# Core 0 owns 120 tokens and the other cores 56: blocks 4 and 5 serve two layers, and some gathered rows are left out

## The chip, the cores and the metric

The kernel runs on all 8 cores of one Trainium2 chip as one program; only the data differ from core to core, and no core waits for another. The metric is the device time in microseconds of the slowest core. A core has five engines, each with its own queue of instructions in a fixed order: PE (TensorE, matmuls), DVE (VectorE), ACT (ScalarE), POOL (GpSimd, which here issues the gathers) and SP (SyncE, which issues the plain loads). They meet through semaphores.

## The reference

A decoder of two layers over 512 tokens of width 1024, in float32. Layer 0 mixes tokens by differential attention (causal, over all tokens), layer 1 by attention over a window of 128 tokens with learned sinks. After each mixer comes a PEER layer: each token's query is scored against two sets of 128 keys in each of 8 heads, the 16 best of either set are combined to 256 candidates, and the 16 best of those name experts, a row of `u` and a row of `v` each.

```python
s1, i1 = lax.top_k(sc[:, :, 0], K)
s2, i2 = lax.top_k(sc[:, :, 1], K)
cand = (s1[..., :, None] + s2[..., None, :]).reshape(Tb, PK_HEADS, K * K)
...
u = u_emb[eidx]
hval = jax.nn.gelu(jnp.einsum('thkd,td->thk', u, xb, ...), approximate=False)
w = (g * hval).astype(xb.dtype)
return jnp.einsum('thk,thkd->td', w, v_emb[eidx])
```

Each token so reads 8 x 16 = 128 rows of `u` and 128 of `v`, 4 KB each, which share nothing with the next token's. Each half layer ends in `x = LayerNorm(alpha * x + f(x))`.

## The kernel before

**Tiling.** Each core owns 64 tokens. Since the layer-1 window reaches 128 tokens back, a core computes layer 0 for 192 tokens (6 blocks of 32, numbers 0 to 5) and layer 1 for its own 64 (blocks 6 and 7). Rows 0 to 127 of the 192 live in `xA` (the halo, which layer 1 needs as keys only), the last 64 in `xB`.

**Lead-in.** SP loads x and the layer-0 weights, ACT and DVE split them in a high and a low part, PE projects keys, queries and values of all 512 slots. In this part the attention of block 0 and part of block 1 is done too. It ends when the first experts of block 0 are chosen.

**The 256 steps.** From then on the kernel is a loop over 8 blocks x 32 steps. In a block the 128 partitions are 4 quarters of 32 tokens; quarter q handles heads 2q and 2q + 1, and step k handles expert k of these 32 (2 heads x 16 experts). One step is a gather of 128 rows of 8 KB (`u` and `v` side by side, L533, from the list `eidx`) into one of 6 `ring` slots, the dot product with the token on DVE (`dot`, L1331), gelu and weight on ACT (`weigh`, L1067 and L1071), and four matmuls that add the weighted `v` into PSUM (`sum_experts`, L737). POOL may issue gather s when PE has finished step s - 6 (ring slot free) and the indices of its half block are written: `idx_ready`, 16 gathers for each half (hh = 0, 1).

**What sets the order of the rest.** All other work stands between the steps: after step k of block m each engine runs the stages that its plan lists there, in that order, on its one queue. Such stages are `scores`, `maxima`, `exps`, `combine`, `values` (attention of layer 0), `first_queries` (PEER queries of layer 0), `route` (choice of experts: on DVE six parts for each half block, of which part 4 writes `eidx`, L1272), and for layer 1 `norm_rows`, `turn`, `keys_values`, `queries`, `window_scores`, `window`, `window_values`, `output`, `add_window`, `moments`, `norm`, `route_queries`. `join_sums` (ACT, L1099) and `add_sums` (DVE, L1405) take a block's finished sums. Before, rules such as `own_block_plan` give these positions. The first indices of blocks 1 to 7 are written after steps 30, 52, 76, 104, 136, 188 and 220. Layer 1's own block 6 begins with the sums of block 4, and block 7 with those of block 5.

**Loads in the loop.** SP loads the layer-1 weights when the buffers of layer 0 are free: `sw_w` (5 MB, L369) after the last attention values, small tensors (L373), `wo1` (4 MB, L375) and the PEER query weights `wq` (4 MB, L377). Gain and shift of each layer norm come in rows (`vectors`, L326), broadcast to the partitions that the norm runs on.

## Time and profile before

| | us |
|---|---|
| median of 3 runs (lowest, highest) | 1072.66 (1069.92, 1081.89) |
| the profiled execution | 1078.8 |
| span of its slowest core, core 1 | 1077.0 |
| spans of the other cores | 1061.7 to 1073.1 |
| first gather issued, first dot product (core 1) | 178.5, 186.1 |
| first dot products of blocks 1 to 7 (core 1) | 297.6, 406.3, 507.1, 653.4, 754.7, 862.3, 972.1 |
| last dot product begins | 1064.0 |

The profiled execution took 1078.8 us, 1.8 above its slowest core's span and 6.1 above the median. Times in the rows are microseconds from the start of core 1's span. "Idle before" is the time in which the engine stood still just before the instruction, with the one that released it; a wait for two semaphores is put down to the one that came last by the profile, and a row that names an engine which had long been done means another.

### The profile page before, as it was taken

What the parts mean: (1) busy time and instruction counts of PE and PEld (TensorE: products, weight loads), DVE (VectorE), ACT (ScalarE), POOL (GpSimd) and SP (SyncE); (2) the same over time, 40 slices, a digit from 0 to 9 for tenths busy, and PEclk for the clock granted to TensorE, in tenths of its full rate; (3) what the DMA queues carried; (4) which work ended last, traced back from release to release, by engine and by line L of the source; (5) the groups of instructions that cost most, each with busy time, mean ns of one, the idle gap of its engine ahead of it and who ended that gap; (6) DMA issues with size and microseconds to landing.
All of it is one profiled execution on the core that took longest, in us unless ns stands there. A gap on an engine that the chain in (4) does not pass through costs nothing.

```text
span 1077.0 us, 13675 instructions; the slowest of 8 cores (1061.7 to 1077.0 us)
## 1 busy us (share of the span) xinstructions
PE 552.0 (51%) x4994; PEld 267.0 (25%) x4994; DVE 659.2 (61%) x1597; ACT 431.4 (40%) x1019; POOL 295.1 (27%) x263
## 2 busy tenths in 40 slices
PE   4898963356335555446345113373566356733332
PEld 3786741112112112113112000030333023310000
DVE  3656236666687786886476125864665875678344
ACT  3665324354536536455325112152433343343222
POOL 0000002332323343233223114334423332233440
PEclk9899985567566666567566555565666666665555
DMA  6449602999699999999999999999999899889994
GB/s 186 145 133 291 205 30 78 314 334 330 232 305 338 301 337 332 321 343 303 340 327 341 318 335 337 340 335 331 341 335 310 309 324 344 280 293 324 339 340 200
DMA packets 45475, 312.34 MB, mean 290 GB/s; under 512 B 5464, under 2 KB 6360, under 8 KB 11488
## 3 DMA queue, kind: packets, MB, share of 16 engines
q0 software_dynamic: 36864, 268.45, 74.3%
q1 hardware_dynamic: 8544, 43.02, 12.9%
q8 instruction: 39, 0.64, 0.2%
q14 instruction: 28, 0.23, 0.1%
HBM read 311.19 MB, written 0.26 MB: 289 GB/s over the span
## 4 chain that ended last, share of the span: by engine, by line
DMA 34%; PE 25%; DVE 25%; ACT 11%; issue 4%; POOL 1%; SPq 0%; POOLq 0%; ACTq 0%; DVEq 0%
DMA ring<-in_pk_uv,ew_eidx 32%; DVE ring L1331 8%; PE accA L737 6%; DMA da_w<-in_da_w 3%; ACT ew_by_token L1099 2%; ACT ew_gelu L1067 2%; ACT ew_diag L1071 1%; PE accB L691 1%; PE cb L651 1%; PE cb L858 1%; DVE ew_stats L1411 1%; PE cb L869 1%; ACT L1067 1%; POOL ring L533 1%; ACT L963 1%
## 5 line engine op out<-in xcount | busy, mean ns | idle before, releaser
L533 POOL DMA_INDIRECT ring<-in_pk_uv,ew_eidx x256 | 294.3, 1149 | 757.9 <-PE accA L737 562.0
L737 PE MATMUL accA<-ring,ew_diag 128*32 128x256 f32 x2048 | 247.4, 574 | 463.9 <-ACT ew_diag L1071 460.4
L1331 DVE SCALAR_TENSOR_TENSOR ring<-ring,ew_xrep 128x1024 f32<-128x1024 f32 x256 | 310.0, 1223 | 212.8 <-DMA ring<-in_pk_uv,ew_eidx 211.0
L1067 ACT ACTIVATE ew_gelu<-sel,ew_h 128x32 f32<-128x32 f32 x256 | 81.8, 320 | 424.4 <-DVE ring L1331 420.1
L737 PEld LDWEIGHTS accA<-ring,ew_diag 128*32 128x32 f32 x2048 | 53.9, 134 | 628.0 <-ACT ew_diag L1071 578.4
L1071 ACT ACTIVATE ew_diag<-ew_gelu,ew_gates 128x32 f32<-128x32 f32 x256 | 82.3, 321 | 9.2
L1339 DVE TENSOR_TENSOR da_whl<-da_w,da_whl 128x1024 fp32r<-128x1024 f32 x24 | 29.3, 1221 | 20.5 <-ACT da_whl L937 20.5
L1099 ACT ACTIVATE ew_by_token<-cb 32x256 f32<-32x256 f32 x48 | 18.0, 375 | 44.5 <-PE cb L651 17.9
L937 ACT ACTIVATE da_whl<-da_w 128x1024 fp32r<-128x1024 f32 x24 | 25.3, 1059 | 25.3 <-DMA da_w<-in_da_w 25.0
L1067 ACT ACT_TABLE_LOAD x27 | 34.6, 1283 | 0.5
L691 PE MATMUL accB<-ew_wq,ew_xTb 128*32 128x256 f32 x384 | 32.6, 500 | 0.5 <-ACT ew_xTb L1021 0.5
L570 PE MATMUL accA<-da_xh,da_whl 128*128 128x512 f32 (+1 forms) x64 | 23.7, 370 | 17.4 <-DVE da_xl L1522 13.8
L651 PE MATMUL cb<-da_wo,da_oT 128*32 128x256 f32 x384 | 28.6, 461 | 0.4 <-ACT da_oT L1003 0.4
L1405 DVE SCALAR_TENSOR_TENSOR ew_xB<-ew_xB,ew_by_token 32x1024 f32<-32x1024 f32 x8 | 9.7, 1213 | 23.4 <-ACT ew_by_token L1099 23.4
L571 PE MATMUL accA<-da_xl,da_whl 128*128 128x512 f32 (+1 forms) x64 | 23.1, 361 | 0.0
L572 PE MATMUL accA<-da_xh,da_whl 128*128 128x512 f32 (+1 forms) x64 | 22.9, 358 | 0.0
L1213 DVE MAX8 ew_top<-ew_sc 128x8 f32<-128x128 f32 x32 | 7.8, 284 | 24.5 <-ACT ew_sc L1042 24.5
L570 PE MATMUL accB<-da_xh,da_whl 128*128 128x512 f32 (+1 forms) x64 | 21.4, 335 | 0.3 <-DVE da_whl L1339 0.3
L572 PE MATMUL accB<-da_xh,da_whl 128*128 128x512 f32 (+1 forms) x64 | 21.2, 332 | 0.0
L571 PE MATMUL accB<-da_xl,da_whl 128*128 128x512 f32 (+1 forms) x64 | 21.2, 332 | 0.0
L1331 DVE DVE_READ_ACCUMULATOR ring<-ring,ew_xrep 128x1 f32 x256 | 20.8, 81 | 0.0
L1361 DVE TENSOR_TENSOR cb<-cb,da_pad 128x1024 f32<-128x1024 f32 (+1 forms) x12 | 13.7, 1141 | 11.5 <-PE cb L611 11.5
(232 smaller groups left out, 998.1 us busy)
## 6 DMA issues: line engine op xcount, KB each, us to landing
da_w<-in_da_w SPq DMA_DIRECT2D x24, 512.0 KB, 4.9
ew_sw_w<-in_sw_w SPq DMA_DIRECT2D x1, 5120.0 KB, 24.8
da_wo<-in_da_w_o SPq DMA_DIRECT2D x4, 1024.0 KB, 9.8
ring<-in_pk_uv,ew_eidx POOLq DMA_INDIRECT x256
ew_wo<-in_sw_w_o SPq DMA_DIRECT2D x1, 4096.0 KB, 39.3
ew_wq<-in_pk_wq SPq DMA_DIRECT2D x1, 4096.0 KB, 45.8
ew_wq<-in_pk_wq SPq DMA_DIRECT2D x1, 3072.0 KB, 13.4
da_x_stage<-in_x_t SPq DMA_DIRECT2D x4, 512.0 KB, 9.7
```

What stands on the lines that cost most here:

```text
L533: pool.indirect_dma_start(out=ring[s % RING], out_offset=None, in_=a[f"pk_uv{int(m >= BLOCKS0)}"], in_offset=bass.IndirectOffsetOnAxis(ap= ...
L570: pe.matmul(part, whl[:, slot, 0, cols], xh[:, c, toks], start=(c == 0), stop=False)
L571: pe.matmul(part, whl[:, slot, 0, cols], xl[:, c, toks], start=False, stop=False)
L572: last = pe.matmul(part, whl[:, slot, 1, cols], xh[:, c, toks], start=False, stop=(c == C - 1))
L651: last = pe.matmul(bank[quad], oT0[:, c], wo[:, c, cols], start=(c == 0), stop=(c == HEADS - 1))
L691: last = pe.matmul(accB[quad, 1, 0:D // QUARTERS], xTb[:, c], wq[:, c, cols], start=(c == 0), stop=(c == C - 1))
L737: pe.matmul(accA[quad, m % 2, 0:D // QUARTERS], diag[:, s % 4], ring[s % RING][:, D:][:, cols], start=(k == 0), stop=(k == STEPS - 1)).the ...
L1067: act.activation(spread[:, s % 4], sel[:], ACT.Gelu, scale=h[:, m % 2, at]).then_inc(gelu_done, 1)
L1071: act.activation(diag[:, s % 4], spread[:, s % 4], ACT.Copy, scale=gates[:, m % 2].rearrange("p a b -> p (a b)")[:, at]).then_inc(diag_rea ...
L1099: last = act.activation(by_token[part, cols], bank[quad, 0:D // QUARTERS], ACT.Copy)
L1331: dve.scalar_tensor_tensor(out=u, in0=u, scalar=1.0, in1=xrep[:, b], op0=ALU.mult, op1=ALU.mult, accum_out=h[:, b, k:k + 1]).then_inc(dot_ ...
L1339: dve.tensor_tensor(whl[:, g % SLOTS, 1], w[:, g % W_RING], whl[:, g % SLOTS, 0].bitcast(F32), ALU.subtract).then_inc(wl_ready, 1)
```

## The change

**Tokens.** Core 0 owns 120 tokens, the other seven 56 each. The number of blocks stays 8 on every core. Core 0 has no halo: its blocks 0 to 3 are layer 0 of its 120 tokens, blocks 4 to 7 layer 1 of them. The others do layer 0 for 184 tokens in blocks 0 to 5 and layer 1 for 56 in blocks 6 and 7. So blocks 4 and 5 are layer 0 on seven cores and layer 1 on core 0. One program does both: every core computes both candidates for these blocks (the layer-0 mix, and the layer-1 window attention of tokens 0 to 63 of its rows) and blends them with factors of 0 and 1, `first_core` and `others` (new stages `fade` and `offer` on ACT, `choose` on DVE). The window attention now runs four times instead of twice, the first two times over 64 keys.

**Rows left out.** 120 and 184 are no multiples of 32: block 3 on all cores has 24 new tokens, and so has block 6. The 8 slots that are over in each quarter get indices past the end of the table, and the gather has a bounds check that leaves such rows unread: 32 of 128 rows, in 64 of 256 gathers. In these two blocks the dot product writes its product to PSUM (`products`) instead of over the gathered row, and each waits for the one before it.

**Tables and order.** `u` and `v` of both layers are one table, and the offset of the layer is added when `eidx` is written. A table `BETWEEN` says what stands after each of the 256 steps, engine by engine. On DVE `maxima` uses one fused add-and-maximum for each of the two maps in place of an add, a maximum and a scaling, and `route` handles both key sets with one set of instructions, so that it has five parts of which part 3 writes `eidx`. The first indices of blocks 1 to 7 now follow steps 27, 46, 83, 122, 152, 188 and 218. All of layer 0's gain rows of layer norm 2 come in one load for 128 partitions (`ln2_0`, 2 x 512 KB); `norm_rows` is gone.

```diff
 LAMBDA_INIT = 0.8 - 0.6 * math.exp(0.0)
-OWN = T // CORES
 WINDOW = 128
+FIRST_OWN = 120
+OWN = (T - FIRST_OWN) // (CORES - 1)
 Q = OWN + WINDOW
 Q0 = T - Q
+KEYS = 192
 PH = 8
 NK = 128
...
 QUARTERS = P // TB
 HH = PH // QUARTERS
 STEPS = HH * K
-BLOCKS0 = Q // TB
-BLOCKS = BLOCKS0 + OWN // TB
-A_BLOCKS = WINDOW // TB
+BLOCKS0 = 6
+BLOCKS = 8
+A_BLOCKS = 4
+FIRST_SLOT = [Q0, Q0 + 32, Q0 + 64, Q0 + 96, T - 64, T - 32]
+PARTIAL = (3, 6)
 RING = 6
...
@@ -52,7 +56,132 @@
 W_RING = 2
-LN2_0, LN1_1, LN2_1, SW_BO = 0, 2, 4, 6
+AFTER = P + TB
+BETWEEN = {
...
+        93: [("turn_exps", 0)], 95: [("window_values", 0), ("turn_output", 0)],
+        98: [("output", 0, 0), ("output", 0, 1)], 105: [("queries", 1, 0)], 106: [("queries", 1, 1)],
+        108: [("turn", 1), ("route_queries", 0, 0)], 109: [("route_queries", 0, 1)], 111: [("turn_route_queries", 0)],
...
@@ -367,148 +508,56 @@
             sp.wait_ge(av0_done, UNITS * BLOCKS0)
             sp.dma_start(sw_w[:], a["sw_w"]).then_inc(sw_w_loaded, 16)
+            sp.wait_ge(sc_done, QUARTERS * A_BLOCKS)
+            sp.dma_start(keys[:], a["keys_mid"]).then_inc(keys_loaded, 16)
+            sp.wait_ge(op0_done, QUARTERS * BLOCKS0)
+            sp.dma_start(wo1[:], a["sw_w_o"]).then_inc(wo1_loaded, 16)
             sp.wait_ge(x0_ready, BLOCKS0)
-            for dst, name in ((rows, "rows"), (cos, "cos_q"), (sin, "sin_q"), (bias, "sw_b"), (sinks, "sw_sinks"),
-                              (masks, "mask_1")):
+            vectors("ln2_0", slice(0, P), ln2_0_loaded)
+            for dst, name in ((cos, "cos_q"), (sin, "sin_q"), (bias, "sw_b"), (sinks, "sw_sinks"),
+                              (masks_a, "mask_a"), (masks_b, "mask_b"), (bo, "sw_bo")):
                 sp.dma_start(dst[:], a[name]).then_inc(w1_loaded, 16)
             sp.dma_start(bv[:], a["sw_bv"].partition_broadcast(P)).then_inc(w1_loaded, 16)
-            sp.dma_start(wo1[:], a["sw_w_o"]).then_inc(wo1_loaded, 16)
             sp.wait_ge(rq0_tok_done, QUARTERS * BLOCKS0)
             sp.dma_start(wq[:], a["pk_wq"][1]).then_inc(wq1_loaded, 16)
-            vectors(norm_of(0, 0))
-            vectors(norm_of(1, 0))
...
+            normed("halo", 0)
+            vectors("ln1_1", HALVES[0], ln1_1_loaded[0])
+            normed("mixed", 0)
+            vectors("ln_mid", QUAD[0], mid_loaded[0])
+            normed("halo", 1)
+            vectors("ln1_1", HALVES[1], ln1_1_loaded[1])
+            normed("mixed", 1)
+            vectors("ln_mid", QUAD[1], mid_loaded[1])
             sp.wait_ge(sc_done, QUARTERS * BLOCKS0)
             sp.dma_start(keys[:], a["pk_keys"][1]).then_inc(keys_loaded, 16)
-            for j in range(2):
-                sp.wait_ge(x_ready, norm_of(j, 0) + 1)
...
-                sp.wait_ge(x_ready, norm_of(j, 2) + 1)
-                sp.dma_start(out[own_rows[j]], xB[own_rows[j]]).then_inc(stored, 16)
-            sp.wait_ge(stored, 32)
-        W1_LOADED = 112
...
                     pool.indirect_dma_start(
-                        out=ring[s % RING], out_offset=None, in_=a[f"pk_uv{int(m >= BLOCKS0)}"],
-                        in_offset=bass.IndirectOffsetOnAxis(ap=eidx[:, m % 2, k:k + 1], axis=0)
+                        out=ring[s % RING], out_offset=None, in_=a["pk_uv"],
+                        in_offset=bass.IndirectOffsetOnAxis(ap=eidx[:, m % 2, k:k + 1], axis=0),
+                        bounds_check=DEPTH * NK * NK - 1, oob_is_err=False
                     ).then_inc(got[s % RING], 16)
...
-                    own.link(dve.tensor_tensor(eq, rank[:, half].unsqueeze(2).broadcast_to([P, K, K]),
-                                               iota_rank[:].unsqueeze(1).broadcast_to([P, K, K]), ALU.is_equal))
-                    own.link(dve.tensor_tensor(eq, eq, idf[:, half, hh].unsqueeze(1).broadcast_to([P, K, K]),
+                elif part == 3:
+                    own.link(dve.tensor_tensor(equal, rank[:].unsqueeze(3).broadcast_to([P, 2, K, K]),
+                                               iota_rank[:].unsqueeze(1).unsqueeze(1).broadcast_to([P, 2, K, K]),
+                                               ALU.is_equal))
+                    own.link(dve.tensor_tensor(equal, equal, idf[:, :, hh].unsqueeze(2).broadcast_to([P, 2, K, K]),
                                                ALU.mult))
-                    own.link(dve.tensor_reduce(eij[:, half], eq, AX.X, ALU.add))
-                    if half == 0:
-                        return
+                    own.link(dve.tensor_reduce(eij[:], equal, AX.X, ALU.add))
                     own.link(dve.scalar_tensor_tensor(out=eidf[:], in0=eij[:, 0], scalar=float(NK), in1=eij[:, 1],
...
+                    dve.tensor_scalar(eidx[:, b, ks], eidf[:], offsets[:, m:m + 1], None, ALU.add).then_inc(idx_ready, 1)
...
-                dve.scalar_tensor_tensor(out=u, in0=u, scalar=1.0, in1=xrep[:, b], op0=ALU.mult, op1=ALU.mult,
+                if m in PARTIAL:
+                    dve.wait_ge(dot_done, s)
+                    if k == 0:
+                        dve.wait_ge(mid_tok_out, 2)
+                        if m > A_BLOCKS:
+                            dve.wait_ge(k_raw_ready, 2)
+                    u_times_x = products
+                else:
+                    u_times_x = u
+                dve.scalar_tensor_tensor(out=u_times_x, in0=u, scalar=1.0, in1=xrep[:, b], op0=ALU.mult, op1=ALU.mult,
                                          accum_out=h[:, b, k:k + 1]).then_inc(dot_done, 1)
...
                 dve.wait_ge(s0_done, s + 1)
-                own.link(dve.tensor_tensor(cb[:, 0:2, 0:L], cb[:, 0:2, 0:L],
-                                           pad[:, 0:L].unsqueeze(1).broadcast_to([P, 2, L]), ALU.add))
-                at = P - TB - (Q0 + b * TB - (L - P))
-                own.link(dve.tensor_tensor(cb[:, 0:2, L - P:L], cb[:, 0:2, L - P:L],
-                                           after[:, at:at + P].unsqueeze(1).broadcast_to([P, 2, P]), ALU.add))
-                own.link(dve.tensor_reduce(nmax0[:, s % 2], cb[:, 0:2, 0:L], AX.X, ALU.max, negate=True))
-                dve.tensor_scalar(nmax0[:, s % 2], nmax0[:, s % 2], SCALE, None, ALU.mult).then_inc(nmax0_ready, 1)
+                at = P - (FIRST_SLOT[b] - (L - AFTER))
+                own.link(dve.tensor_tensor(cb[:, 0:2, L - AFTER:L], cb[:, 0:2, L - AFTER:L],
+                                           after[:, at:at + AFTER].unsqueeze(1).broadcast_to([P, 2, AFTER]), ALU.add))
+                for r in range(2):
+                    dve.tensor_tensor_reduce(out=cb[:, r, 0:L], in0=cb[:, r, 0:L], in1=pad[:, 0:L], scale=-SCALE,
+                                             scalar=-NEG, op0=ALU.add, op1=ALU.min,
+                                             accum_out=nmax0[:, s % 2, r:r + 1]).then_inc(nmax0_ready, 1)
             def combine(s):
...
                 dve.wait_ge(op_out, j + 1)
-                add_up(xB, own_rows[j])
+                add_up(*mixed_rows(j))
+            def choose(j):
+                if j < 2:
+                    dve.wait_ge(faded, j + 1)
+                    dve.scalar_tensor_tensor(out=xB[QUAD[j]], in0=xA[QUAD[j]], scalar=first_core[QUAD[j]],
+                                             in1=xB[QUAD[j]], op0=ALU.mult, op1=ALU.add).then_inc(chosen, 1)
+                else:
+                    dve.wait_ge(offered, j - 1)
+                    dve.wait_ge(rq_out, j - 1)
+                    old = QUAD[j - 2]
+                    dve.scalar_tensor_tensor(out=xB[QUAD[j]], in0=xB[old], scalar=others[old], in1=by_token[old],
+                                             op0=ALU.mult, op1=ALU.add).then_inc(chosen, 1)
...
+                if kind != "halo":
+                    dve.wait_ge(x_ready, n + 1)
             def keys_values(n):
-                part, cols = (slice(0, P), slice(0, P)) if n == 0 else (
-                    own_rows[n - 1], slice(WINDOW + (n - 1) * TB, WINDOW + n * TB))
+                part, cols = KEY_ROWS[n], KEY_COLS[n]
                 M = part.stop - part.start
                 dve.wait_ge(kv_done, n + 1)
-                dve.tensor_tensor(v1[part, int(n > 0)], cb[part, 3, 0:P], bv[part], ALU.add).then_inc(v_ready, 1)
+                bank = accB[:, 0, 0:P] if n == 1 else cb[:, 3, 0:P]
...
+        seen &= known[None] & ((place[key_slots][None] >= 0) | (place[query_slots][:, None] < 0))
+        near = np.tile(np.where(seen, 0.0, NEG).astype(np.float32).reshape(4, TB, KEYS), (1, 4, 1)).transpose(1, 0, 2)
+        mine["mask_a"], mine["mask_b"] = near[:, 0:2, 0:2 * TB], near[:, 2:4]
+        mine["keys_mid"] = a["pk_keys"][int(first)]
+        mine["ln_mid"] = a["ln2_1" if first else "ln2_0"]
+        mine["first_core"], mine["others"] = (np.full((P, 1), v, np.float32) for v in (first, not first))
+        offsets = np.zeros((TB, BLOCKS), np.float32)
+        offsets[:, 4 if first else 6:] = NK * NK
+        gone = slice(FIRST_OWN - 3 * TB, TB)
+        offsets[gone, 3] = DEPTH * NK * NK
+        offsets[gone if first else slice(0, 2 * TB - OWN), 6] = DEPTH * NK * NK
+        mine["offsets"] = np.tile(offsets, (QUARTERS, 1))
```

Three places of the order, each row an instruction with its line, what it writes and reads, its size and the semaphores that it waits for.

DVE before, from step 29 to the first indices of block 1 (`ew_scratch` holds the comparison of ranks, `ew_eij` the two halves of the index):

```order
L1331 SCALAR_TENSOR_TENSOR ring,ew_h<-ring,ew_xrep 128x1024 [waits ew_got5,ew_dve_step]
L1258 TENSOR_TENSOR ew_scratch<-ew_rank,iota_rank 128x256 [waits ew_dve_step]
L1260 TENSOR_TENSOR ew_scratch<-ew_scratch,ew_idf 128x256 [waits ew_dve_step]
L1262 TENSOR_REDUCE ew_eij<-ew_scratch 128x16 [waits ew_dve_step]
L1331 SCALAR_TENSOR_TENSOR ring,ew_h<-ring,ew_xrep 128x1024 [waits ew_got0,ew_dve_step]
L1258 TENSOR_TENSOR ew_scratch<-ew_rank,iota_rank 128x256
L1260 TENSOR_TENSOR ew_scratch<-ew_scratch,ew_idf 128x256 [waits ew_dve_step]
L1262 TENSOR_REDUCE ew_eij<-ew_scratch 128x16 [waits ew_dve_step]
L1265 SCALAR_TENSOR_TENSOR ew_eidf<-ew_eij 128x16 [waits ew_dve_step]
L1272 CAST ew_eidx<-ew_eidf 128x16 [waits ew_dve_step]
```

DVE in the changed kernel, from step 27 to the same indices:

```order
L1449 SCALAR_TENSOR_TENSOR ring,ew_h<-ring,ew_xrep 128x1024 [waits ew_got3,ew_dve_step]
L1368 TENSOR_TENSOR ew_scratch<-ew_rank,iota_rank 128x512
L1371 TENSOR_TENSOR ew_scratch<-ew_scratch,ew_idf 128x512 [waits ew_dve_step]
L1373 TENSOR_REDUCE ew_eij<-ew_scratch 128x32 [waits ew_dve_step]
L1374 SCALAR_TENSOR_TENSOR ew_eidf<-ew_eij 128x16 [waits ew_dve_step]
L1381 TENSOR_SCALAR ew_eidx<-ew_eidf,ew_offsets 128x16 [waits ew_dve_step]
```

The six instructions on 256 elements are three on 512, and they stand three steps earlier; the offset is added where the cast was.

SP before, the large loads of layer 1 and what the SP queue waits for ahead of each (five small tensors between `ew_cos` and `ew_wo` are left out here):

```order
L369 DMA ew_sw_w<-in_sw_w 128x10240 [waits ew_av0_done]
L373 DMA ew_gain<-in_rows 8x1024 [waits ew_x0_ready]
L373 DMA ew_cos<-in_cos_q 128x192
L375 DMA ew_wo<-in_sw_w_o 128x8192
L377 DMA ew_wq<-in_pk_wq 128x8192 [waits ew_rq0_tok_done]
```

SP in the changed kernel, the same stretch (the eight small tensors ahead of `ew_wq` are left out):

```order
L510 DMA ew_sw_w<-in_sw_w 128x10240 [waits ew_av0_done]
L512 DMA ew_keys<-in_keys_mid 128x1024 [waits ew_sc_done]
L514 DMA ew_wo<-in_sw_w_o 128x8192 [waits ew_op0_done]
L466 DMA ew_gain<-in_ln_0 128x1024 [waits ew_x0_ready]
L466 DMA ew_shift<-in_ln_0 128x1024
L522 DMA ew_wq<-in_pk_wq 128x8192 [waits ew_rq0_tok_done]
```

`ew_wo` (wo1) now goes ahead of the gain and shift rows, and these are 128 partitions wide; a second table of keys (`keys_mid`) is new.

DVE in the changed kernel at step 89, where layer 1 begins (`ew_xB` is the last of layer 0's first norms, `ew_xA` with 64 partitions the first halo norm):

```order
L1449 SCALAR_TENSOR_TENSOR ring,ew_h<-ring,ew_xrep 128x1024 [waits ew_got5]
L1544 RECIPROCAL ew_rstd<-ew_std 32x1 [waits ew_rows0_loaded,ew_std0_ready]
L1545 SCALAR_TENSOR_TENSOR ew_xB<-ew_xB,ew_mv,ew_gain 32x1024
L1547 SCALAR_TENSOR_TENSOR ew_xB<-ew_xB,ew_rstd,ew_shift 32x1024 [waits ew_dve_step]
L1529 BN_STATS ew_stats<-ew_xA 64x6 x2
L1531 BN_AGGR ew_mv<-ew_stats 64x2 [waits ew_dve_step]
L1532 TENSOR_SCALAR ew_var<-ew_mv 64x1 [waits ew_dve_step]
L1544 RECIPROCAL ew_rstd<-ew_std 64x1 [waits ew_ln2_0_loaded,ew_std_ready]
L1545 SCALAR_TENSOR_TENSOR ew_xA<-ew_xA,ew_mv,ew_gain 64x1024
L1547 SCALAR_TENSOR_TENSOR ew_xA<-ew_xA,ew_rstd,ew_shift 64x1024 [waits ew_dve_step]
L1449 SCALAR_TENSOR_TENSOR ring,ew_h<-ring,ew_xrep 128x1024 [waits ew_got0]
```

Before, the first norm of the halo stood after step 144, in block 4. Now it stands after step 89 in block 2, right behind the norm that SP waits for (`ew_x0_ready`) before it issues the gain rows.

## Rows read from the trace of the kernel before

**Rows 1.** Cores: span and mean granted TensorE clock, slowest core.

```profile
core 1: 1077.0 us, clock 0.654
```

**Rows 2.** The page: DMA share in 40 slices; queues: packets, MB, share of 16 engines.

```profile
DMA  6449602999699999999999999999999899889994
q0 software_dynamic: 36864, 268.45, 74.3%
q1 hardware_dynamic: 8544, 43.02, 12.9%
```

**Rows 3.** Windows, blocks 0 to 7: us; busy PE, PEld, DVE, ACT, POOL; PEclk; DMA share; GB/s.

```profile
186.10:297.60 111.50, 52.06 (x567) 18.77 (x567) 73.24 (x186) 51.84 (x123) 35.52 (x32) 0.61 0.92 302
297.60:406.30 108.70, 53.34 (x610) 20.54 (x610) 89.55 (x234) 51.48 (x120) 34.95 (x31) 0.67 0.99 319
406.30:507.10 100.80, 55.58 (x650) 23.52 (x654) 76.96 (x191) 55.12 (x128) 32.15 (x30) 0.65 0.98 326
507.10:653.40 146.30, 50.51 (x506) 18.34 (x494) 64.98 (x165) 40.63 (x106) 38.56 (x35) 0.57 0.99 332
653.40:754.70 101.30, 46.86 (x338) 15.10 (x338) 65.81 (x171) 32.01 (x84) 40.21 (x32) 0.55 1.00 336
754.70:862.30 107.60, 57.95 (x584) 27.41 (x580) 70.83 (x179) 42.59 (x111) 36.96 (x32) 0.64 0.97 324
862.30:972.10 109.80, 60.04 (x588) 28.05 (x588) 75.51 (x199) 44.46 (x114) 33.89 (x32) 0.64 0.91 310
972.10:1064.00 91.90, 33.88 (x256) 6.46 (x256) 47.34 (x91) 24.83 (x72) 36.05 (x27) 0.50 0.98 342
```

**Rows 4.** Waits of DVE, blocks 0, 3, 4, 6 in turn: total us, times, longest.

```profile
DVE ring L1331 <- DMA ring<-in_pk_uv,ew_eidx: 36.3, 21, 6.1
DVE ring L1331 <- DMA ring<-in_pk_uv,ew_eidx: 73.2, 22, 14.0
DVE ring L1331 <- DMA ring<-in_pk_uv,ew_eidx: 34.5, 23, 2.4
DVE ring L1331 <- DMA ring<-in_pk_uv,ew_eidx: 3.5, 2, 2.0
```

**Rows 5.** Windows near the end of core 1, columns as in rows 3.

```profile
1040.00:1045.00 5.00, 1.58 (x16) 0.40 (x16) 1.30 (x4) 1.29 (x4) 1.81 (x2) 0.50 1.00 341
1055.00:1060.00 5.00, 2.16 (x16) 0.40 (x16) 2.53 (x5) 1.28 (x4) 0.00 (x0) 0.50 1.01 428
```

**Rows 6.** Timeline of POOL, first gather of blocks 1, 6, 7: start, us, [idle before].

```profile
289.56 1.67 POOL L533 DMA_INDIRECT ring<-in_pk_uv,ew_eidx  x1 [15.63 <-PE accA L737]
852.77 0.94 POOL L533 DMA_INDIRECT ring<-in_pk_uv,ew_eidx  x1 [10.37 <-PE accA L737]
962.60 0.93 POOL L533 DMA_INDIRECT ring<-in_pk_uv,ew_eidx  x1 [9.78 <-PE accA L737]
```

**Rows 7.** Timeline: first and last piece of the chain to block 7.

```profile
864.34 1.53 ACT L1099 ACTIVATE ew_by_token<-accA 32x256 f32<-32x256 f32 x4
962.16 0.17 DVE L1272 CAST ew_eidx<-ew_eidf 128x16 uint32<-128x16 f32 x1
```

**Rows 8.** Groups of DVE by form: busy us, mean ns; idle before.

```profile
L1361 DVE TENSOR_TENSOR cb<-cb,da_pad 128x1024 f32<-128x1024 f32 x8 | 9.8, 1231 | 9.1 <-PE cb L611 9.0
L1364 DVE TENSOR_TENSOR cb<-cb,da_after 128x256 f32<-128x256 f32 x8 | 3.5, 432 | 0.3
L1366 DVE TENSOR_REDUCE da_nmax<-cb 128x2 f32<-128x1024 f32 x8 | 9.8, 1224 | 0.3
L1405 DVE SCALAR_TENSOR_TENSOR ew_xB<-ew_xB,ew_by_token 32x1024 f32<-32x1024 f32 x8 | 9.7, 1213 | 23.4 <-ACT ew_by_token L1099 23.4
```

**Rows 9.** DMA issues from the page: KB each, us to landing.

```profile
ew_sw_w<-in_sw_w SPq DMA_DIRECT2D x1, 5120.0 KB, 24.8
ew_wo<-in_sw_w_o SPq DMA_DIRECT2D x1, 4096.0 KB, 39.3
```

**Rows 10.** The gather's instruction on POOL: ns min/median/max.

```profile
L533 POOL DMA_INDIRECT ring<-in_pk_uv,ew_eidx x256: 932/938/1987, 178.5 to 1051.8; - x128
```

612 lines of the change are left out of this document (357 added, 255 removed).

## The prediction

> **What bounds the kernel now.** I read the cores first: core 1 is the slowest, at a mean clock of 0.654 [rows 1], and all that follows is core 1. Next the page's slices: from the first gathers on, the DMA row stands at 9 almost throughout, and the gather queue alone takes 74.3% of the span [rows 2]. That is 0.743 x 1077.0 / 256 = 3.13 us of all 16 DMA engines for one gather of 128 rows. 32 such gathers are 100 us, so I cut the loop at the first dot product of each block [rows 3]. Blocks 2 and 4 take 100.8 and 101.3, the floor. Block 3 takes 146.3, since layer 1's weights come in there (332 GB/s, share 0.99). Blocks 0, 5 and 6 take 111.5, 107.6 and 109.8, with DMA shares of 0.92, 0.97 and 0.91.
>
> Full DMA engines are not yet the bound: a queue stays busy while another engine sets the pace. So the next view is what DVE waits for. Of block 4 it stood 34.5 us for a gather to land, in block 3 73.2, in block 0 36.3, but in block 6 only 3.5 of 109.8 [rows 4]. Blocks 3, 4 and 7 wait for data; block 6 does not. There the bound is a chain. POOL's gaps show it: before the first gathers of blocks 1, 6 and 7 it stood 15.63, 10.37 and 9.78 us [rows 6], while about 3 us are usual, for the indices came late. The chain to block 7 begins with the sums of block 5 at 864.34 and ends with the indices at 962.16 [rows 7]: 98 us in which PE, ACT and DVE hand each other layer 1 of the block.
>
> **The change part by part**, against the profiled 1078.8.
>
> *Lead-in.* One unit of layer-0 attention had an add (1231 ns), a masked add (432), a maximum (1224) and a tiny scaling. By the first two rows, 768 elements cost 799 ns, 1.04 each [rows 8]. The masked add on 320 elements is then 0.50 us, and each fused operation on 512 about 0.70, if it runs at the speed of an add: 1.9 us for 2.9. Fused operations are in no row; from half price (a gain of 0.7 more) to double (a loss of 0.4) the total over 12 units is -20 to +5 us of DVE time, mostly beside the gathers. Few units stand on the way to the first gather, and block 1's units grow from 384 to 512 columns: -1.
>
> *Block 0 to 1.* POOL stood 15.63 before gather 32, whose indices followed step 30, though the slot was free after step 26. They now follow step 27. Three steps are up to 9.4 us; the DMA share of 0.92 says that only 0.08 x 111.5 = 9 were lost: -7.
>
> *Block 1.* DVE is busy 89.55 of 108.7 [rows 3]; four fused units give 4 back, and some routing moves to blocks 0 and 2, where DVE has room. The DMA share is 0.99 already: -2.
>
> *Blocks 2 and 3.* They took 247.1 together. In block 3 each gather reads 96 rows. Its price is in no row. It cannot be above 3.13 us, unless the check itself costs. Below, the bound is the speed of one DMA engine: at the end of core 1, whose span is the longest by 4 us and more, the engines moved 428 GB/s at share 1.01, where they moved 341 at share 1.00 shortly before [rows 5]. If rows are dealt out in groups and the left-out ones spare 4 of 16 engines wholly, 12 engines move 0.786 MB at 428 x 12/16 = 321 GB/s: 2.45 us. Rows 5 also hint why full gathers are slower than that: the cores take bandwidth from each other, and the last one is alone. All cores are light in the same blocks, so I take 2.65, nearer to the lower end: 32 x 0.48 = -15, between 0 and -22. The Trainium skill speaks against the change here (DMA: Bandwidth & Descriptors, The descriptor swizzle): engine 8 x (partition >> 6) + ((partition >> 2) & 7) serves a partition, so that slots 24 to 31 of every quarter belong to engines 6, 7, 14 and 15, and the other twelve keep their full eight rows. By the rule with an unchanged pace the -15 would be 0; no row names an engine, and the case is the first rival below.
>
> More is loaded ahead of block 4: the second keys (0.5 MB), gain rows for 128 and 64 partitions (1.6 instead of 0.5), the first middle rows (0.3), small ones (0.2), less the last keys (0.5), which move behind: 1.6 MB at 332 GB/s, +5. These loads stand in SP's queue behind wo1, and DVE waits for the gain rows at step 89. `ew_sw_w` landed 24.8 us after issue and `ew_wo` 39.3 [rows 9]; issued after steps 75 and 83, wo1 may still be on its way at 89. I cost this stall at +2: wo1, gain rows and wq are some 10 MB, 30 us in which the DMA engines do work that must be done anyway. Without that cover it is 10 to 25 us. The six full slots then wait on DVE.
>
> *Bounds check on POOL.* The gather's instruction takes 938 ns, at most 1987 [rows 10]. Even at 1987 it is under 2.65: nothing. It would bind from 3.3 times its median.
>
> *Block 4.* The second half of the halo (64 rows), the window attention of 32 tokens, two norms and a blend (`choose`, an operation like L1405's 1213 ns [rows 8]) fall here: some 15 us of DVE on top of 65.81 [rows 3], and the waits of PE and ACT for each other that block 6 shows. DVE's 34.5 us of waiting cover it mostly. The indices come after step 122 instead of 104, where the slot is free after 122; block 5's come after 152, free after 154: +3.
>
> *Block 5.* As before, with one blend more and the same position of its chain (188): +1.
>
> *Block 6.* Its gathers are light too, but DVE waited only 3.5 us for them. The chain decides, and it holds one blend more (1.2) and two dot products less (2.6, since the indices follow step 218, not 220). The dot product that writes PSUM is in no row; on 1024 elements the add in PSUM takes 1231 ns and the one in SBUF 1213 [rows 8], so it costs nothing, and its wait for its predecessor at most the 0.1 us of a hand-over, 3 in the block, which I put in the range. In all -3, between -8 and +3.
>
> *Block 7 and the tail*: full gathers, the same norms, 0.
>
> Sum: -1 -7 -2 -15 +5 +2 +3 +1 -3 = -17. The profiled execution would be 1062; it stood 6.1 above the median, so I take the same step from 1072.66: **1055 us**. Its own range is 1043 to 1067.
>
> **The rivals.**
>
> *The left-out rows save nothing.* If the engines that keep rows keep all their rows, and their pace stays what it is, a gather ends no sooner: 3.13. For it: a gather is done when its slowest engine is. Against it: the rise to 428 GB/s once neighbours stop. Then the -15 goes, and 1 us of block 6: 1055 + 16 = 1071, no change.
>
> *Bytes alone count.* If the pace is that of the bytes, a light gather takes 3.13 x 0.75 = 2.35. Blocks 2 and 3 give 25 instead of 15, and if in block 6 the chain finds shorter queues, 2 more: 1055 - 12 = 1043. For it: shares of 0.99 at only 336 GB/s [rows 3]. Against it: 12 engines would need 334 GB/s, above 321. The Trainium skill (DMA: Bandwidth & Descriptors, Where 436 GB/s comes from) takes some 358 GB/s of HBM for each core as the bound, which would be 2.2 us for a light gather; no row here reaches that rate while all cores run.
>
> *Slower: layer 1's chain sets the pace of blocks 3 to 5 as well.* Before, only blocks 5 and 6 carried it; now blocks 2 to 6 do. The place is DVE's and PE's queue between steps 89 and 154. Each block's dot products stand behind stages that wait for another engine, as in block 6. If block 4 then takes block 6's 109.8 and 5 us of added DVE work, it costs 14 where I have 3, block 5 costs 7 instead of 1, block 6 +5 instead of -3, and the chain eats block 3's light gathers (-15 to 0): 1055 + 11 + 6 + 8 + 15 = 1095. It decides where the chain from step 89 to 122 is longer than the steps there: 7 x 3.13 + 26 x 2.65 + 25 for loads = 116 us. It was 98 [rows 7], to which the gain rows' wait comes; it needs 18 us of that. Half of it would give 1075.
>
> **Chances.** Forecast 0.44; no saving from rows 0.24; bytes 0.17; chain 0.13; that the order of some stage undoes it elsewhere 0.02. A measurement of this kernel tells about 1%, 10.7 us, from no change. Of the forecast's 0.44 some 0.38 lie below 1062, with the bytes' 0.17 and a little of the no-saving case 0.57 faster; 0.27 within 1%; 0.16 slower. The range: 1078 takes in the no-saving case with its loads dearer and half the chain's cost, 1030 the bytes' case with the boundary and the fused operations at their best.
>
> **What would show it.** Gather queue: 1/16 fewer megabytes, 251.7. Block 3's gathers 2.65 us apart once wq has landed. POOL's gap before gather 32 near 6 us, not 15.63. Block 4 near 104, DVE waiting under 20 us for gathers. Block 6 near 107 with DVE waiting for almost none. A wait of DVE for the gain rows (`ew_rstd` after a load) near step 89 of 5 to 20 us. I am wrong if light gathers take 3 us, if block 4 or 5 exceeds 110, or if POOL's instruction has grown.

## The result and the profile after

The changed kernel took 1062.69 us in the median of 4 runs (1056.44 to 1074.05), the kernel before 1074.2 in the runs beside it. The ratio is 0.9863, with a 95% interval from 0.9814 to 0.9911: 1.4% faster, where 1.65% (1055 for 1072.66) had been forecast. In the profiled execution cores 4 to 7 ran at a lower granted clock (0.633 to 0.661) than cores 0 to 3 (0.664 to 0.676), so core 1 is read again, with a span of 1051.6 us against 1077.0 in [rows 1], and the terms are compared on cores 0 to 3.

The windows of blocks 0 to 7 on core 1, cut at the first dot products as in [rows 3]: us; busy PE, PEld, DVE, ACT, POOL; PEclk; DMA share; GB/s.

```profile
183.80:288.00 104.20, 61.54 (x676) 24.91 (x680) 77.49 (x216) 57.50 (x132) 34.82 (x32) 0.63 0.99 329
288.00:389.30 101.30, 58.75 (x694) 25.17 (x687) 81.05 (x208) 60.23 (x138) 42.44 (x33) 0.65 0.99 331
389.30:553.70 164.40, 64.37 (x777) 31.83 (x776) 86.35 (x218) 64.83 (x148) 34.95 (x32) 0.66 0.92 307
553.70:642.60 88.90, 49.32 (x547) 19.82 (x546) 63.41 (x149) 36.84 (x98) 39.11 (x33) 0.63 0.77 298
642.60:744.80 102.20, 51.95 (x528) 21.68 (x528) 79.95 (x198) 44.37 (x115) 41.05 (x33) 0.62 0.99 335
744.80:848.40 103.60, 55.59 (x596) 27.17 (x596) 72.57 (x176) 46.84 (x116) 37.39 (x32) 0.65 0.95 327
848.40:946.70 98.30, 57.71 (x596) 27.59 (x596) 78.78 (x196) 43.09 (x112) 36.39 (x31) 0.64 0.72 270
946.70:1038.50 91.80, 33.52 (x248) 6.27 (x248) 47.18 (x85) 23.68 (x69) 33.19 (x27) 0.50 0.97 331
```

The long block is now block 2, with 164.4 us, and no longer block 3: nearly all loads of layer 1 (16.3 MB) fall into it. It is also the block whose DMA share fell (0.92 for 0.98). The two light blocks, 3 and 6, show shares of 0.77 and 0.72, near 12/16. The mean periods over cores 0 to 3, against the forecast's terms:

| | before | after | difference | forecast |
|---|---|---|---|---|
| first dot product | 184.7 | 183.4 | -1.3 | -1 |
| block 0 | 108.2 | 103.9 | -4.3 | -7 |
| block 1 | 107.6 | 100.3 | -7.3 | -2 |
| blocks 2 and 3 | 245.5 | 254.3 | +8.8 | -8 |
| block 4 | 101.5 | 103.0 | +1.5 | +3 |
| block 5 | 106.4 | 103.3 | -3.1 | +1 |
| block 6 | 108.7 | 98.0 | -10.7 | -3 |
| block 7 | 93.2 | 91.4 | -1.8 | 0 |

The sum is -18.2 where -17 had stood, but out of other terms: blocks 2 and 3 are 17 worse, blocks 1, 5 and 6 are 17 better. It is the mean of four cores in one execution; by the ratio, the time of the slowest core fell by 14.7 us.

A part of some differences is only where the cuts fall. On cores 0 to 3 the DMA queue read the rows of 31.7 gathers during block 0 before and of 32.5 after, and during block 1 of 33.1 and 31.8, because before the ring was nearly empty when block 1 began (gather 32 had waited 15.63 us). At 3.2 us a gather this hides 2.6 us of block 0's gain and adds 3.9 to block 1's. For 32 gathers each, block 0 gained 7.0 us and block 1 3.3, close to the forecast's 7 and 2. In block 5 the same (32.5 and 31.7 gathers) leaves less than 1 of the 3.1 us.

Two readings of the views named in the prediction came as it said. Timeline of POOL, first gather of block 1 (15.63 before in [rows 6]):

```profile
276.78 0.99 POOL L582 DMA_INDIRECT ring<-in_pk_uv,ew_eidx  x1 [6.60 <-DVE ew_eidx L1381]
```

Queues, from the page (packets, MB, share). The left-out rows are packets of 4 bytes, so their number is unchanged, and the 251.68 MB are the 251.7 of the forecast:

```profile
q0 software_dynamic: 36864, 251.68, 67.7%
q1 hardware_dynamic: 9776, 45.52, 13.1%
```

Where blocks 2 and 3 lose their time, the long waits of PE and DVE in block 2 for something other than a gather show (us in total, times, longest):

```profile
PE accB L743 <- ACT ew_xTb L1102: 22.9, 2, 22.5
PE cb L811 <- issue: 17.1, 1, 17.1
DVE ew_rstd L1544 <- DMA ew_shift<-in_ln: 13.5, 1, 13.5
```

There are two stalls. The first is at steps 77 to 81. L743 is `first_queries` of block 4: PE runs it behind step 77, but ACT copies its input (`copy_first`) only behind step 81. `ew_sw_w` was loading from 431 to 448, and DVE waited up to 11.0 us for a gather between these steps, so PE stood 22.5 us, the sums of steps 78 to 81 stood behind it, and POOL had no free slot. The window shows what that cost, 0.19 x 30 = 5.7 us of DMA time:

```profile
467.27 0.99 POOL L582 DMA_INDIRECT ring<-in_pk_uv,ew_eidx  x1 [26.21 <-PE accA L789]
450.00:480.00 30.00, 14.70 (x194) 7.21 (x194) 17.60 (x57) 11.63 (x28) 6.75 (x7) 0.68 0.81 294
```

On every core gather 84 came 22 to 27 us after the one before it. The second stall is at step 89. L811 is `turn`, the first stage of layer 1 on PE. It stands behind step 89, and the sums of steps 90 and on stand behind it. The timeline shows it and the norm that it follows:

```profile
520.72 0.15 DVE L1544 RECIPROCAL ew_rstd<-ew_std 64x1 f32<-64x1 f32 x1 [13.53 <-DMA ew_shift<-in_ln]
522.09 1.28 DVE L1547 SCALAR_TENSOR_TENSOR ew_xA<-ew_xA,ew_rstd,ew_shift 64x1024 f32<-64x1024 f32 x1
529.32 1.08 PE L811 MATMUL cb<-ident,ew_xA 64*128 64x64 f32 x8 [17.10 <-issue]
```

No gather was issued from 505.5 to 536.0, 30.5 us. Windows of that stretch and of the next 27 us:

```profile
505.50:536.00 30.50, 11.56 (x128) 7.77 (x132) 10.05 (x18) 7.21 (x15) 0.99 (x1) 0.64 1.00 325
536.00:563.00 27.00, 15.08 (x156) 8.11 (x152) 16.93 (x48) 13.03 (x39) 7.66 (x6) 0.65 0.61 181
```

In the first stretch the loads keep the DMA engines full, so nothing is lost there. In the second the loads are soon through (the last piece of `wq` begins at 541), gathers are issued only as the stages between `turn` and `window_values` let the sums through (four between 529 and 556), and 0.39 x 27 = 10.5 us of DMA time go unused. So the price of a stall is not the wait itself but how far it reaches beyond its cover.

### The profile page after: what moved, and what is told of

Same layout as the page of the kernel before. It is cut to its first block, busy times and chain, and to the rows that moved or that the text cites. A ratio compares the mean times of both kernels' runs of the same rounds, so it can differ in the third digit from the quotient of the medians.

```text
span 1072.2 us, 15266 instructions; the slowest of 8 cores (1042.3 to 1072.2 us)
## 1 busy us (share of the span) xinstructions
PE 611.9 (57%) x5570; PEld 316.0 (29%) x5570; DVE 676.3 (63%) x1630; ACT 465.2 (43%) x1087; POOL 300.4 (28%) x263
## 3 DMA queue, kind: packets, MB, share of 16 engines
q0 software_dynamic: 36864, 251.68, 67.7%
## 4 chain that ended last, share of the span: by engine, by line
DMA 31%; PE 27%; DVE 20%; ACT 10%; issue 9%; another core or an unknown queue 1%; SPq 1%; POOL 1%; POOLq 0%; DVEq 0%; ACTq 0%
DMA ring<-in_pk_uv,ew_eidx 28%; PE accA L789 6%; DVE ring L1449 5%; PE cb L701 2%; PE cb L932 2%; ACT ew_by_token L1208 2%; DVE accB L1449 2%; ACT ew_gelu L1170 1%; DMA ew_shift<-in_ln 1%; DMA da_x_stage<-in_x_t 1%; ACT L1170 1%; DVE ew_stats L1529 1%; PE cb L948 1%; PE accB L743 1%
## 5 line engine op out<-in xcount | busy, mean ns | idle before, releaser
L582 POOL DMA_INDIRECT ring<-in_pk_uv,ew_eidx x256 | 299.6, 1170 | 747.0 <-PE accA L789 485.5
L789 PE MATMUL accA<-ring,ew_diag 128*32 128x256 f32 x2048 | 237.3, 568 | 295.7 <-ACT ew_diag L1174 287.5
L1449 DVE SCALAR_TENSOR_TENSOR ring<-ring,ew_xrep 128x1024 f32<-128x1024 f32 x192 | 232.4, 1223 | 156.5 <-DMA ring<-in_pk_uv,ew_eidx 155.0
L789 PEld LDWEIGHTS accA<-ring,ew_diag 128*32 128x32 f32 x2048 | 59.4, 136 | 441.7 <-ACT ew_diag L1174 366.1
L1449 DVE SCALAR_TENSOR_TENSOR accB<-ring,ew_xrep 128x1024 f32<-128x1024 f32 x64 | 79.0, 1234 | 36.5 <-DMA ring<-in_pk_uv,ew_eidx 32.4
L743 PE MATMUL accB<-ew_wq,ew_xTb 128*32 128x256 f32 x384 | 34.3, 527 | 20.8 <-ACT ew_xTb L1102 20.3
L1208 ACT ACTIVATE ew_by_token<-cb 32x256 f32<-32x256 f32 x72 | 27.0, 375 | 43.6 <-PE cb L932 11.8
L701 PE MATMUL cb<-da_wo,da_oT 128*32 128x256 f32 x384 | 34.4, 533 | 3.0 <-ACT da_oT L1084 3.0
L620 PE MATMUL accA<-da_xh,da_whl 128*128 128x512 f32 (+1 forms) x64 | 25.8, 403 | 17.4 <-DVE da_xl L1651 15.1
L1018 ACT ACTIVATE da_whl<-da_w 128x1024 fp32r<-128x1024 f32 x24 | 25.3, 1060 | 23.2 <-DMA da_w<-in_da_w 22.9
L743 PEld LDWEIGHTS accB<-ew_wq,ew_xTb 128*32 128x32 f32 x384 | 15.3, 148 | 37.0 <-ACT ew_xTb L1102 20.7
L661 PE MATMUL cb<-da_rot_k,da_rot_q 64*32 64x512 f32 (+1 forms) x192 | 20.0, 814 | 6.4 <-ACT ew_sc L1143 4.2
L948 PE MATMUL cb<-ew_wq,ew_xTb 128*32 128x256 f32 x256 | 22.0, 501 | 1.8 <-ACT ew_xTb L1193 1.8
## 6 DMA issues: line engine op xcount, KB each, us to landing
ew_sw_w<-in_sw_w SPq DMA_DIRECT2D x1, 5120.0 KB, 23.9
```

The lines of the kernel that those rows point to most:

```text
L582: pool.indirect_dma_start(out=ring[s % RING], out_offset=None, in_=a["pk_uv"], in_offset=bass.IndirectOffsetOnAxis(ap=eidx[:, m % 2, k:k + ...
L620: pe.matmul(part, whl[:, slot, 0, cols], xh[:, c, toks], start=(c == 0), stop=False)
L701: last = pe.matmul(bank[quad], oT0[:, c], wo[:, c, cols], start=(c == 0), stop=(c == HEADS - 1))
L743: last = pe.matmul(accB[quad, 1, 0:D // QUARTERS], xTb[:, c], wq[:, c, cols], start=(c == 0), stop=(c == C - 1))
L789: pe.matmul(accA[quad, m % 2, 0:D // QUARTERS], diag[:, s % 4], ring[s % RING][:, D:][:, cols], start=(k == 0), stop=(k == STEPS - 1)).the ...
L948: last = pe.matmul(cb[quad, 2, 0:D // QUARTERS], xTb[:, c], wq[:, c, cols], start=(c == 0 and j > 1), stop=(c == C - 1))
```

## Experiments

Each is the changed kernel with one edit. "Loop" is the time from the first to the last dot product, mean of all eight cores: 872.4 before, 856.3 in the changed kernel, and it varies by some 6 us from one profile to another (blocks 0 to 6 took 765.1 in the changed kernel and 771.6 and 771.2 in two runs that differ from it in block 7 alone); most single blocks vary by 1 to 2. Other block periods are means of all eight cores too: 165.0 for block 2 of the changed kernel, 89.8 for 3, 99.1 for 6, 91.3 for 7 (on cores 0 to 3 alone 164.3, 90.0, 98.0 and 91.4).

### What the left-out rows give

```diff
-        offsets[gone, 3] = DEPTH * NK * NK
-        offsets[gone if first else slice(0, 2 * TB - OWN), 6] = DEPTH * NK * NK
```

> All 128 rows are gathered in blocks 3 and 6 too (the 8 slots that are over read valid rows, whose sums nobody uses); bounds check, product in PSUM and order as they are. If leaving rows out is what makes the light blocks short: block 3 goes from 88.9 us to about 32 x 3.1 = 99, block 6 from 98.3 to 104 to 108, and the whole from 1062.7 to 1073 to 1082. If block 6 owes its 98.3 to the order of its chain alone: block 6 stays within 2 us of 98, and the whole comes to about 1073. If left-out rows save nothing: block 3 stays at 89 to 91 and the whole at 1063 to 1066.

Measured: 1084.64 us, ratio 1.009 (1.0056 to 1.0124); loop 874.9; block 3 102.2, block 6 102.8, block 7 93.0. So the left-out rows give 12.4 us in block 3, 3.7 in block 6, and 18.6 of the loop. The whole is 2.6 us above the expected range. Without the left-out rows the change is slower than the kernel before: its other parts, the check among them, together cost 0.9%. "Nothing is saved" is refuted. Windows of blocks 3 and 6 of this run:

```profile
551.40:653.20 101.80, 53.52 (x547) 20.60 (x546) 63.44 (x149) 36.56 (x98) 39.29 (x33) 0.60 0.96 328
861.80:967.20 105.40, 59.60 (x596) 28.59 (x596) 78.72 (x197) 43.41 (x113) 36.22 (x32) 0.61 0.95 321
```

DVE's work is the same as in the light blocks (63.4 and 78.7); the share rose to 0.96 and 0.95. Block 6 was so not at its chain's limit: DVE waited 15.1 us for gathers in it in the changed kernel, where it had waited 3.5 before [rows 4].

In this run blocks 2 and 3 can be compared with the kernel before, as both read all rows. Windows of core 1 around the two stalls:

```profile
440.00:480.00 40.00, 13.26 (x196) 6.67 (x194) 17.36 (x57) 11.33 (x27) 7.91 (x8) 0.70 0.81 287
530.00:560.00 30.00, 17.75 (x180) 10.15 (x180) 17.02 (x48) 15.85 (x47) 8.63 (x6) 0.67 0.80 261
```

At the first stall 7.6 us of DMA time go unused, at the second 6.0; in the kernel before both blocks stand at 0.98 and 0.99 [rows 3].

### Check and dot product

```diff
-                        in_offset=bass.IndirectOffsetOnAxis(ap=eidx[:, m % 2, k:k + 1], axis=0),
-                        bounds_check=DEPTH * NK * NK - 1, oob_is_err=False
+                        in_offset=bass.IndirectOffsetOnAxis(ap=eidx[:, m % 2, k:k + 1], axis=0)
...
-                if m in PARTIAL:
+                if False:
                     dve.wait_ge(dot_done, s)
...
                     u_times_x = products
                 else:
                     u_times_x = u
```

(and the two lines of the run before that leave out rows)

> All rows are gathered, the gather has no bounds check, and the dot products of blocks 3 and 6 don't wait for each other (their product still goes to PSUM). Against the run with all rows (1084.6, ratio 1.009): if check and wait cost nothing, the same within 3 us, with POOL's gather instruction within 30 ns of its 1170. If the check slows POOL or the descriptors: 5 us or more faster, POOL's instruction under 1100 ns.

The edit does one thing more than is said there: with the branch off, the product goes over the gathered row again, in all 256 steps, and not to PSUM.

Measured: 1076.03 us, ratio 1.001 (0.9985 to 1.0034), which is 0.8% less than with all rows and check; loop 869.1 for 874.9. POOL's median is 938 ns, as before [rows 10], where it is 991 with the check; its mean 1162 for 1177. So the time fell as in the second branch of the expectation, while the mean of POOL's instruction stayed within 30 ns, as in the first, and far from the 1100. What is left of the change, new division, order and fused operations, is no gain and no loss against the kernel before. The check costs 53 ns an instruction in the median. Check, wait and PSUM product together cost 5.8 us by the loops, which is no more than two profiles of the same code can differ, and 8.6 by the medians, where the two intervals lie apart. The PSUM product is a part of it: on core 1 such a dot product takes 1236 ns and 136 to read the sum, the other 1225 and 82, so 64 of them are 4.2 us of DVE time. No block holds the difference (block 5 2.8 us on the mean of all cores, 0.7 on cores 0 to 3; block 2 1.1; block 6 1.0), and which of the three edits gives it was not told apart.

### Which rows are left out

```diff
-        offsets[gone, 3] = DEPTH * NK * NK
-        offsets[gone if first else slice(0, 2 * TB - OWN), 6] = DEPTH * NK * NK
+        offsets[3::4, 3] = DEPTH * NK * NK
+        offsets[3::4, 6] = DEPTH * NK * NK
```

> Blocks 3 and 6 leave out every fourth slot (3, 7, ... 31 of each quarter) in place of the last eight, 32 of 128 rows as before; the experts of these tokens are left out of the sums. If a DMA engine serves fixed groups of four neighbouring partitions, the changed kernel spares four engines wholly and leaves twelve with all their rows, and the spread slots spare each engine a quarter: a light gather falls from 2.78 us to 0.75 x 3.1 = 2.35, the DMA share of block 3 rises from 0.77 towards 0.95, block 3 goes from 88.9 to 76 to 82 us (DVE is busy for 63 of them), block 6 to 94 to 98, the whole to 1047 to 1057. If the bytes of all cores set the pace and no single engine does, both patterns take the same: block 3 within 2 us of 89, the whole within 4 us of 1063.

Measured: 1052.37 us, ratio 0.978 (0.9749 to 0.9812); block 3 85.8, block 6 96.8. Windows of blocks 3 and 6:

```profile
543.80:630.00 86.20, 51.04 (x547) 20.43 (x546) 63.65 (x148) 36.51 (x98) 39.33 (x33) 0.64 0.89 301
836.60:934.40 97.80, 57.93 (x596) 27.86 (x596) 78.83 (x196) 42.99 (x112) 37.40 (x31) 0.64 0.79 271
```

The same number of rows is read, yet the share rises from 0.77 to 0.89 and block 3 falls by 4 us, where 7 to 13 had been expected. The 8 KB packets took 382 ns in the mean in this block, on core 1, and 334 in block 3 of the changed kernel, at nearly the same GB/s (301 and 298). So spreading takes two packets of eight off each engine, but gives up the quicker pace that came with four engines at rest, and fewer bytes alone do not bring it. Six packets in a row at 382 ns would be 2.3 us, and the gathers are 2.68 apart, so something else sets the pace by then. The output lacks tokens here, so this is no version to use; one would have to put the eight empty slots at every fourth place.

Two runs put the same question to block 7, where little other work stands between gathers:

```diff
-PARTIAL = (3, 6)
+PARTIAL = (3, 6, 7)
...
+        offsets[24:32, 7] = DEPTH * NK * NK      # last_four
+        offsets[16:32, 7] = DEPTH * NK * NK      # last_half
```

> The changed kernel with block 7 light as well: slots 24 to 31 of each quarter are left out there and the products go to PSUM (the last block's experts of these tokens are missing from the sums). In block 7 little other work stands between gathers, DVE is busy for 47 of 91.8 us. If twelve engines with all their rows set the time, and their neighbours' silence helps them: a gather goes from 2.87 to 2.55 to 2.65 us, block 7 to 82 to 85 us. If bytes alone count: 2.87 x 0.75 = 2.15, block 7 69 us. If nothing is saved: 90 to 92.

> As the run before, but slots 16 to 31 of each quarter are left out in block 7, half the rows. If fixed groups of four partitions belong to an engine, eight engines keep all their rows: a gather takes at least 8 packets one behind the other on each; at the 334 ns that a packet took in the light block 3 that is 2.67 us, and at a packet time that falls further with less traffic 2.2 to 2.5: block 7 70 to 84 us, only a little under the run with a quarter left out. If bytes alone count: 1.43 us a gather, so that DVE's 1.23 us and POOL's 1.17 come into reach, block 7 46 to 52 us.

Measured: block 7 takes 77.5 us with a quarter left out and 76.7 with half, 91.3 with none. The first is below the 82 to 85 that were expected and above the 69 of bytes alone, the second in its range. Their output lacks tokens as well. Windows of block 7, a quarter and then half left out:

```profile
963.50:1041.60 78.10, 32.86 (x246) 6.29 (x248) 49.17 (x86) 23.64 (x68) 28.85 (x27) 0.50 0.73 293
```

```profile
953.40:1030.20 76.80, 32.83 (x245) 6.22 (x248) 49.18 (x86) 23.54 (x68) 28.59 (x27) 0.50 0.51 201
```

Half the rows go, the share falls to 0.51 and the bytes to 201 GB/s, and the gather is no shorter. By the rows that core 1 read in the block, the queue needed 3.19 us for a gather with all rows, 2.70 with a quarter left out and 2.64 with half (the block divided by 32 is less, 2.42 and 2.40, as rows of its first gathers are read ahead of it). Twelve engines, or eight, carry their full eight rows each and set the time: eight packets at 320 ns are 2.56. That is what a grouping of four neighbouring partitions gives. The Trainium skill (DMA: Bandwidth & Descriptors, The descriptor swizzle) assigns slots 24 to 31 of every quarter to engines 6, 7, 14 and 15, and slots 16 to 31 to eight engines. The shares of 0.73 and 0.51 agree with it.

What changes is the pace of the engines that still have work: a packet of 8 KB takes 385 ns in the mean in the changed kernel's full block 7, 320 with a quarter left out and 321 with half. The median is 309 to 311 in all three; what goes is the slow packets, those over 350 ns, from 30% to 2%. In the window from 1055 to 1060 of the kernel before [rows 5], with all sixteen engines at work, all packets took 309; cores 0, 3, 4 and 7 had read their last rows by then, each on its own clock, and cores 2, 5 and 6 not. Whether it is the number of working engines, on all cores together, or which four of them rest, no run separates.

### What holds the gathers at step 89

```diff
-            vectors("ln2_0", slice(0, P), ln2_0_loaded)
+            vectors("ln2_0", HALVES[1], ln2_0_loaded)
...
+                if n:
                     dve.wait_ge({"halo": ln2_0_loaded, ...
```

> The first norm of layer 1's chain (after step 89) uses the layer-0 rows that are there and does not wait for its own gain rows, of which only the half for partitions 64 to 127 is then loaded (0.5 MB less, 1.6 us): the scales of 64 tokens are other ones. If the wait of 13.5 us for these rows is lost time: block 2 goes from 164.4 to about 150 to 153, the whole to 1050 to 1053. If the rest of layer 1's first stages, which stand in one piece on PE, ACT and DVE, are what holds the gathers: block 2 stays over 158, the whole 1057 to 1062.

Measured: 1061.67 us, ratio 0.9872 (0.9825 to 0.9919); block 2 162.3, 2.7 less, of which 1.6 are the bytes. The second branch of the expectation came. The norm was done at 514.2 on core 1, but PE's `turn` began at 530.05:

```profile
PE cb L811 <- issue: 13.9, 1, 13.9
```

So the wait for the gain rows that the prediction named lay beside another: `turn` also waits for layer 1's small loads (`w1_loaded`), behind the gain rows in SP's queue.

```diff
-        89: [..., ("turn", 0), ("keys_values", 0)], 91: [("queries", 0, 0), ("queries", 0, 1), ("turn_keys", 0)],
+        93: [("turn", 0), ("keys_values", 0)], 95: [("queries", 0, 0), ("queries", 0, 1), ("turn_keys", 0)],
```

(and likewise the other stages of index 0 on PE, ACT and DVE)

> The first pass of layer 1 (moments, norm, turn, keys_values, queries, window_scores to output of index 0) stands four steps later on PE, ACT and DVE: its first norm after step 93 in place of 89. If the stall is lost time because the ring's six gathered slots wait behind the norm: four more gathers are issued while the gain rows land, block 2 goes from 164.4 to 152 to 156, the whole to 1051 to 1056. If the chain to the indices of block 4 (after step 122) is the tighter bound: block 2 falls, but block 3 grows by as much (from 88.9 to 97), and the whole stays within 3 us of 1063.

Measured: 1070.96 us, ratio 0.997 (0.9948 to 0.9991); block 2 141.4, block 3 122.0, together 263.4 for 254.8. Neither branch named so large a loss. Windows of blocks 2 and 3:

```profile
385.70:526.30 140.60, 55.10 (x636) 23.98 (x636) 79.75 (x193) 56.11 (x126) 35.74 (x32) 0.63 0.94 319
526.30:647.30 121.00, 60.66 (x672) 27.79 (x672) 70.29 (x173) 44.21 (x118) 40.17 (x33) 0.61 0.72 268
```

The turn began at 538.39, after 20.0 us in which PE stood. The stall moved into block 3, which is 32 us longer at a share of only 0.72: more of the stall lay beyond the loads.

### Small packets among the gathers

```diff
+            (the small loads: cos_q, sin_q, sw_b, sw_sinks, mask_a, mask_b, sw_bo, sw_bv)
             sp.dma_start(wo1[:], a["sw_w_o"]).then_inc(wo1_loaded, 16)
             sp.wait_ge(x0_ready, BLOCKS0)
             vectors("ln2_0", slice(0, P), ln2_0_loaded)
-            (the small loads)
```

> The changed kernel, but SP issues layer 1's small loads (cos, sin, biases, masks, 0.6 MB) ahead of wo1, after step 83, and no longer behind the gain rows. In the run without the wait for gain rows the first turn of layer 1 on PE still began at 530, so it waits for these small loads. If so, turn begins right behind the norm, at about 524 in place of 529, the gathers resume as much earlier, block 2 goes from 164 to about 159, the whole from 1062.7 to 1057 to 1059. If wq and the other 4 MB loads are what it really waits for: no change, 1060 to 1065.

Measured: 1063.35 us, ratio 0.9906 (0.9874 to 0.9937); block 2 166.9. From the end of block 5's norm to the first `turn` it is 34.4 us on core 1 (23.9 in the changed kernel): later, not earlier. The queues at work say why. First the changed kernel at 484 to 496, while `wo1` is loaded, then this run at 486 to 502, while the small tensors are (packets, MB, share):

```profile
q1 hardware_dynamic: 98, 3.21, 80.1%
q0 software_dynamic: 99, 0.69, 19.2%
```

```profile
q0 software_dynamic: 668, 4.84, 90.3%
q1 hardware_dynamic: 670, 0.30, 7.7%
```

98 to 99, and 668 to 670: while both queues have work, they take turns packet by packet, whatever a packet holds. `wo1` comes in packets of 32 KB and takes 80% of the engines from the gathers with their 8 KB; the small tensors come in packets of 16 to 1536 bytes and get 7.7%. 0.6 MB so need over 20 us as long as gathers run, and whatever stands behind them in SP's queue waits. The Trainium skill (DMA: Bandwidth & Descriptors, Queues, rings and completion order) says that an engine goes round between its queues and switches at packet boundaries. The counts agree, with one packet of the trace for each turn. In the changed kernel the ring was full by then and the gathers silent, so the small loads were quick.

```diff
+            sp.wait_ge(x0_ready, BLOCKS0 - 1)
+            vectors("ln2_0", HALVES[1], ln2_0_loaded)
+            vectors("ln2_0", QUAD[0], ln2_0_loaded)
             sp.wait_ge(op0_done, QUARTERS * BLOCKS0)
+            (the small loads)
             sp.dma_start(wo1[:], a["sw_w_o"]).then_inc(wo1_loaded, 16)
             sp.wait_ge(x0_ready, BLOCKS0)
-            vectors("ln2_0", slice(0, P), ln2_0_loaded)
-            (the small loads)
+            vectors("ln2_0", QUAD[1], ln2_0_loaded)
```

> As the run before, and the gain rows of layer norm 2 that nobody else uses (partitions 0 to 31 and 64 to 127) are issued after block 4's norm, ahead of wo1, so that 0.25 of 1 MB is left for step 89. If the loads in front of the first turn are the stall: the norm is ready at 512 to 514 and the turn begins at 514 to 517 in place of 529; the 10 us in which the DMA engines idled at 536 to 563 then lie beside the load of wq. Block 2 goes to 150 to 155, the whole to 1050 to 1055. If the loads only change places and the chain of PE, ACT and DVE stages costs the same idle time later: blocks 2 and 3 together within 3 us of 254, the whole 1060 to 1064.

Measured: 1065.64 us, ratio 0.9909 (0.9871 to 0.9947); block 2 167.2. The norm that was expected at 512 to 514 came at 523, 34.0 us behind block 5's, and PE stood for it:

```profile
PE cb L814 <- DVE ew_xA L1550: 24.5, 1, 24.5
```

That run left packets, and not order or bytes, as what to change:

```diff
+            sp.dma_start(small[:], a["small"]).then_inc(w1_loaded, 16)
+            sp.dma_start(bo[:], a["sw_bo"]).then_inc(w1_loaded, 16)
-            (the eight small loads; the gain rows as in early_both)
```

> The order of loads of the run early_both, but the seven small tensors of layer 1 lie side by side in memory and come in one transfer with one packet of 4.7 KB for each partition, 128 packets in place of some 900 of 16 to 1536 bytes (the eight rows of the output bias stay apart). In early_both the small packets took from 476 to 505 on core 1, one or two between each two gather packets of 8 KB, and held wo1, gain rows and wq behind them in their queue. If the queues take turns packet by packet and that is what undid early_both: the small tensors are there 8 us after issue, wo1 some 25 us earlier, the first norm of layer 1 is ready before 512 on core 1's clock, its turn begins by 514 (529 in the changed kernel), block 2 goes from 164 to 150 to 156, the whole to 1048 to 1056. If the transfers' bytes alone decide: blocks 2 and 3 stay within 3 us of 254, the whole 1060 to 1065.

Measured: ratio 0.9813 (0.9758 to 0.9869), 1068.91 us beside 1081.55 for the kernel before; block 2 160.4. The turn began at 514.14 on core 1, at the expected place, but 6.7 us of that are a loop that began earlier (177.1 for 183.8). Behind block 5's norm it came 11.9 us, for 34.0 in `early_both` and 23.9 in the changed kernel. Against `early_both` only the packing differs, block 2 is 6.8 us shorter and the intervals lie apart, if barely (to 0.9869, and from 0.9871). So the small packets are what undid the two runs before. Block 2 fell by 5 us against the changed kernel where 8 to 14 had been expected. The interval overlaps that of the changed kernel, so it was timed again:

> The same code as the run packed_early, timed over more rounds, since its interval (0.9758 to 0.9869) and that of the changed kernel (0.9814 to 0.9911) overlap. If the 5 to 6 us that block 2 lost there are a gain of the whole: the ratio to the kernel before lies at 0.980 to 0.984, its upper bound under 0.986, and block 2 is at 158 to 161 on the mean of the cores again. If they are taken back later (blocks 6 and 7 were 1 us longer each in packed_early): the ratio is 0.985 or more.

Measured: 1056.46 us, ratio 0.9807 (0.9754 to 0.9859); loop 849.2, block 2 158.8, 6.2 less than in the changed kernel. Waits of PE and DVE between 495 and 550 on core 1:

```profile
PE cb L892 <- DVE ew_q_rot L1626: 9.9, 1, 9.9
PE cb L818 <- DVE ew_xA L1554: 5.7, 1, 5.7
DVE ew_rstd L1551 <- DMA ew_shift<-in_ln: 7.8, 1, 7.8
```

PE's wait before `turn` (L818) is 5.7 us, where it was 17.1, and POOL issued no gather for 19.4 us, where it was 30.5. The gap of 26.5 us ahead of gather 84, the first stall, is still there; no run touched it. The ratio lies in the expected place. It is faster than both kernels by the point values, by 0.6% than the changed one; the two intervals (to 0.9859, and from 0.9814) still overlap, so that this last step is likely and not proved.

### The fused maxima

```diff
...
-                for r in range(2):
-                    dve.tensor_tensor_reduce(out=cb[:, r, 0:L], in0=cb[:, r, 0:L], in1=pad[:, 0:L], scale=-SCALE, ...
+                own.link(dve.tensor_tensor(cb[:, 0:2, 0:L], cb[:, 0:2, 0:L], pad..., ALU.add))
+                own.link(dve.tensor_reduce(nmax0[:, s % 2], cb[:, 0:2, 0:L], AX.X, ALU.max, negate=True))
+                dve.tensor_scalar(nmax0[:, s % 2], nmax0[:, s % 2], SCALE, None, ALU.mult).then_inc(nmax0_ready, 2)
```

> The maxima of layer-0 attention by the old three operations (add, maximum, scaling) in place of two fused ones; all else as in the changed kernel. If the fused form is what shortened block 1 (from 108.8 to 101.3): by its rows a unit costs 1 to 1.5 us more of DVE, blocks 0 and 1 take 3 to 6 us more together, the lead-in 1 to 3, the whole 1067 to 1071. If the order of the stages did it: blocks 0 and 1 within 1.5 us of 204, the whole 1062 to 1066.

Measured: 1068.52 us, ratio 0.9952 (0.9921 to 0.9982); loop 859.9; block 0 105.0 for 103.6, block 1 100.1 for 100.0. Groups of DVE by shape in the changed kernel (mean ns of one last):

```profile
L1483 DVE CUSTOM_DVE_ANT_0 cb<-cb,da_pad 128x512 f32<-128x512 f32 x20 | 13.5, 715 | 0.3
L1480 DVE TENSOR_TENSOR cb<-cb,da_after 128x320 f32<-128x320 f32 x12 | 5.9, 495 | 4.6 <-PE cb L661 4.6
L1483 DVE DVE_READ_ACCUMULATOR2_ANT da_nmax<- 128x1 f32 x24 | 3.4, 142 | 0.0
```

A fused operation on 512 elements takes 715 ns and 142 more to read its maximum: 0.50 + 2 x 0.86 = 2.2 us a unit, where this run has 0.50 + 1.23 + 1.22 + 0.17 = 3.1. In this run block 0 is 1.4 us longer and block 1 the same, as in the expectation's second branch, so what block 1 gained is not the maxima's. The whole came out as in the first branch: 5.8 us longer by the medians and 0.9% by the ratios, whose intervals lie apart, of which the loop shows 3.6 and no block more than 1.4. Where the rest is was not found.

## Why the prediction was right and wrong

- **Lead-in, -1:** -1.3. The fused pair was put at 0.70 for one operation and the unit at 1.9; the operation took 0.715, but 0.142 more go to reading its maximum, so the unit takes 2.2.
- **Block 0 to 1, -7, and block 1, -2:** -4.3 and -7.3. POOL's gap fell from 15.63 to 6.60, as forecast near 6. Together 12 were gained for 9. The split looks wrong and is not: for 32 gathers each the gains are 7.0 and 3.3, and the rest are gathers that changed block at the cut.
- **Light gathers, -15 in block 3:** right in direction and nearly in size: with all rows 3.19 us each, light 2.81 (2.65 was taken), 12.4 us. The step that gave the ends, 12 engines with their full rows at a higher pace once the others rest, is what block 7 shows, with 320 for 385 ns a packet. The reason given, that all cores together ask for fewer bytes, does not hold alone: with every fourth row left out they ask for as few, and the packets stay at 382. Nor was core 1 alone in [rows 5], as the prediction took it: three other cores read rows until 1058 to 1060 on their own clocks. The rival of unchanged pace falls, and the one of bytes with it.
- **Loads +5 and stall +2 in blocks 2 and 3: this is the step that failed.** With all rows gathered the two blocks take 266.7 us for 245.5 before (cores 0 to 3), +21 where +7 had stood. On core 1 it is +17.6. There the loads grew by 2.0 MB (16.8 for 14.8), 6 us at 330 GB/s, as forecast; the other 12 are DMA time that stood unused (shares of 0.93 and 0.96 over these blocks, before 0.98 and 0.99), where the stall had been put at 2. About half of it lies at the stall at step 89. The prediction did write that this stall costs 10 to 25 us without cover, and took cover for granted: it added up the 10 MB of loads but not the 25 us behind them in which PE, ACT and DVE hand each other the stages of layer 1 and only four gathers are issued. It also named one of two waits: the gain rows, when the small loads behind them would have held PE as long. The other half lies at the stall of `first_queries` at steps 77 to 81, which no term of the prediction holds. That the new positions made it is read from the trace; no run moves them.
- **Bounds check, nothing:** 53 ns an instruction, which was one of the three signs of being wrong, and up to 0.8% for check, dot wait and PSUM product together. The prediction argued from POOL's instruction against the gather's period. That may be too coarse where gathers are issued in bursts; this reason is not shown, and how much of the 0.8% is the check's is open.
- **Block 4 +3, block 5 +1:** +1.5 and -3.1 (of which 2 are the cut). Block 4 stays at 103.0, and DVE waited 16.1 us in it for gathers, under the 20 that were forecast. The rival of the chain did not come in blocks 4 and 5. In block 2 a piece of it did: the stages after step 89 held the gathers, and moving them four steps later made blocks 2 and 3 8.6 us longer.
- **Block 6, -3:** -10.7. Here it was said that the chain decides and light rows give nothing. DVE waited 15.1 us for gathers rather than for almost none; 3.7 us (4.8 on cores 0 to 3) are the light rows, the other 6 remain with all rows. The chain had become shorter: before, DVE waited 28.4 us for ACT and PE in this block, after 1.0 us, while its busy time rose from 75.51 to 78.78. That speaks for the new positions and against the joined `route`, whose gain would be DVE's own work; no run separates them. The two longest of these waits before, and the longest after:

```profile
DVE ew_xB L1405 <- ACT ew_by_token L1099: 10.1, 2, 7.7
DVE ew_o L1511 <- PE cb L838: 7.9, 1, 7.9
DVE ew_xB L1523 <- ACT ew_by_token L1208: 0.5, 1, 0.5
```

The total came within 8 us because blocks 2 and 3 on one side and blocks 1, 5 and 6 on the other missed by 17 each. The likeliest case was the right one for the light gathers, the time it gave was helped by chance. (Its terms give 1072.66 - 17 = 1055.7, for which 1055 was written.)

## What to carry to other kernels

In these runs, rows left out of a gather saved time by what they took off the fullest DMA engine and by the quicker packets that came with engines at rest; spreading them over the partitions gave 4 us a block more than leaving four engines idle. A wait that lies beside a load costs nothing until the load is through, so count how long the stages behind it go on after that, and look at every stretch with a low DMA share, not at the one that you expect. Where a queue of large packets runs, send small constants as one tensor with one packet for each partition: the number of packets sets their time, and that of all loads behind them.

## What the runs showed of the hardware

- Two DMA queues with work shared the engines by packets, one for one (98 to 99, 668 to 670), so a queue's part of the bandwidth went by its packet size: 80.1% at 32 KB against 8 KB, 7.7% below 1.5 KB.
- An index past the end leaves a packet of 4 bytes that takes 7 to 9 ns; a gather with half its rows left out (2.64 us) is hardly shorter than one with a quarter left out (2.70), against 3.19 with all.
- The 8 KB packets took 385 ns in the mean with all sixteen engines busy, 320 with twelve and 321 with eight, with a median of 309 to 311 each time: the difference is in a tail of slow packets. With every fourth row left out, on all sixteen, the mean stayed at 382.
- The bounds check adds 53 ns to the gather's instruction (938 to 991 in the median).
- A dot product of 1024 elements that writes to PSUM takes 1236 ns and 136 to read its sum, one that writes to SBUF 1225 and 82; a fused add-and-maximum on 512 elements in PSUM takes 715 and 142.
